# A chunked recurrence beside projections: the second group of heads one slot behind the first

**Profile.** One profiled execution on the slowest core, in us unless ns is written; L12 is line 12 of the kernel. 1 busy time (PEld: TensorE's weight loads), 2 busy tenths in 40 slices (PEclk: granted clock), 3 DMA queues, 4 the chain that ended last, 5 costly groups with the idle time before them and its releaser, 6 DMA issues. The chain is left out here.

```text
span 874.0 us, 19231 instructions
## 1 busy us (share of the span) xinstructions
PE 860.2 (98%) x7612; PEld 785.9 (90%) x7612; DVE 669.6 (77%) x996; ACT 483.4 (55%) x777; POOL 119.8 (14%) x136
## 2 busy tenths in 40 slices
PE   7999999999999999999999999999999999999998
PEld 7998888888888998898888888899999989899998
DVE  5995987777767776768877777787897686768875
ACT  5574465555544656745555554448824345456462
POOL 2002400000122000031000006660003510100010
PEclk8999999999999999999999999999999999999999
DMA  9543555554556542245555545575433443435451
GB/s 331 191 145 103 187 193 190 184 187 149 178 183 228 191 145 97 97 146 188 181 186 181 185 157 178 188 266 204 144 132 115 123 123 123 121 111 179 151 201 49
DMA packets 23410, 144.50 MB, mean 165 GB/s; under 512 B 2968, under 2 KB 3224, under 8 KB 9648
## 3 DMA queue, kind: packets, MB, share of 16 engines
q1 hardware_dynamic: 22032, 140.26, 46.8%
q0 software_dynamic: 1168, 3.23, 1.9%
q10 hardware_dynamic: 144, 0.06, 0.0%
HBM read 142.47 MB, written 1.06 MB: 164 GB/s over the span
## 5 line engine op out<-in xcount | busy, mean ns | idle before, releaser
L2159 DVE TENSOR_TENSOR lo<-raw,hi 128x1024 fp32r<-128x1024 f32 (+1 forms) x210 | 244.0, 1204 | 11.4 <-ACT hi L1544 8.3
L611 PE MATMUL ps<-X,hi 128*128 128x512 f32 x704 | 221.1, 395 | 0.0
L598 PE MATMUL ps<-X,hi 128*128 128x256 f32 x600 | 173.6, 289 | 0.1
L599 PE MATMUL ps<-X,hi 128*128 128x256 f32 x600 | 169.6, 283 | 0.0
L600 PE MATMUL ps<-X,lo 128*128 128x256 f32 x600 | 169.6, 283 | 0.0
L608 PEld LDWEIGHTS ps<-X,lo 128*128 128x128 f32 x704 | 132.0, 188 | 33.4 <-issue 2.6
L608 PE MATMUL ps<-X,lo 128*128 128x256 f32 x704 | 138.9, 279 | 1.8 <-DVE GU L2359 1.8
L1544 ACT ACTIVATE hi<-raw 128x1024 fp32r<-128x1024 f32 (+1 forms) x109 | 107.7, 988 | 25.6 <-DMA raw<-in_down 12.9
L598 PEld LDWEIGHTS ps<-X,hi 128*128 128x128 f32 x600 | 114.8, 191 | 4.1 <-issue 2.7
L599 PEld LDWEIGHTS ps<-X,hi 128*128 128x128 f32 x600 | 114.9, 192 | 0.4 <-issue 0.2
L600 PEld LDWEIGHTS ps<-X,lo 128*128 128x128 f32 x600 | 114.9, 192 | 0.0
(11 more groups left out here) (443 smaller groups left out, 1441.6 us busy)
## 6 DMA issues: line engine op xcount, KB each, us to landing
raw<-in_wide SPq DMA_DIRECT2D x106, 1024.0 KB, 4.9
raw<-in_down SPq DMA_DIRECT2D x32, 704.0 KB, 4.1
BI<-bias_table POOLq DMA_DIRECT2D x16, 128.0 KB, 4.8
raw<-in_wide SPq DMA_DIRECT2D x3, 512.0 KB, 9.4
X<-in_x SPq DMA_DIRECT2D x1, 1024.0 KB, 13.5
WG<-in_group SPq DMA_DIRECT2D x1, 768.0 KB, 16.4
out<-X SPq DMA_DIRECT2D x3, 256.0 KB, 2.4
cmask<-in_masks POOLq DMA_DIRECT2D x1, 544.0 KB, 7.0
```

Of the source, the lines that this page charges most:

```text
L598: nc.tensor.matmul(dst, wh, xh, start=first, stop=False, skip_group_check=True)
L599: nc.tensor.matmul(dst, wh, xl, start=False, stop=False, skip_group_check=True)
L611: return nc.tensor.matmul(bank, wh, x, start=False, stop=last, skip_group_check=True)
L2159: nc.vector.tensor_tensor(lo[:, s, a:b], raw[:, s, a:b], hi[:, s, a:b].bitcast(F32), ALU.subtract).then_inc(lo_ready, 1)
```

**Starting point.**

| | us |
|---|---|
| time, median of 3 runs | 875.37 (874.43 to 878.29) |
| the profiled execution | 876.02 |
| its span | 874.0 |
| TensorE (PE) busy | 860.2 |
| VectorE (DVE) busy | 669.6 |
| ScalarE (ACT) busy | 483.4 |

**Computes.**

```
u = rms_norm(h, g_pre);  cols = u @ w_in          # 6272 columns: attention, recurrence, gates
def step(state, inp):                              # 256 tokens, per head, state 64 x 64
    r_t, w_t, k_t, v_t, a_t, b_t = inp
    sa = einsum('bhvk,bhk->bhv', state, a_t)
    state = state * w_t + sa (x) b_t + v_t (x) k_t
    return state, einsum('bhvk,bhk->bhv', state, r_t)
_, y = lax.scan(step, s0, xs)
y_b = (group_norm(y) * ln_w + ln_b + bonus) * silu(z)
y_a = attention(qa, ka, va, bias) * silu(za)
merged = sigmoid(gate_a) * (y_a @ p_a) + sigmoid(gate_b) * (y_b @ p_b)
```

**Patch.** The list of slots is made anew: each group has its own list of 17 steps, and the second group's stands one slot behind the first's, so there are 18 slots. The Gram matrices that are needed later, the transposed tokens and the attention's parts are put into other slots. From the tenth slot on (counted from 0) each slot has two quarters; before, from the eleventh. In "apply" and "sa" each group now claims and fills the side banks by itself, in the same first 256 columns, and its result is copied by itself; before, both groups shared one filling of the banks (256 columns each), which was copied once both were there.

```diff
--- before.py
+++ after.py
@@ -470,15 +470,17 @@
             splits.clear()
             return got
 
-        slots = [[("grams", 0, 0)] + quarters(1) + [("grams", 1, 0)]]
-        for lvl in range(5):
-            slots += [both_groups("level_y", lvl), both_groups("level_n", lvl)]
-        slots += [both_groups("apply"), both_groups("chunks"), both_groups("scan", 2), both_groups("scan", 3),
-                  both_groups("sa") + both_groups("state"), both_groups("yt")]
-        beside = {2: [("grams", 0, 1)], 4: [("grams", 1, 1)], 6: both_groups("lv"), 8: [("grams", 0, 2)], 10: [("grams", 1, 2)]}
-        turned_in = {1: both_groups("tok", 2), 3: both_groups("tok", 3), 5: both_groups("tok", 0), 6: both_groups("tok", 1)}
-        LOGITS, TURNS, VALUES = (7, 9, 12, 14), (8, 10, 13, 15), (9, 11, 14, 16)
-        SHARE = {0: 4, 11: 2, 12: 2, 13: 2, 14: 2, 15: 2, 16: 2}
+        def recurrence(g):
+            steps = [[("grams", g, 0)]]
+            for lvl in range(5):
+                steps += [[("level_y", g, lvl)], [("level_n", g, lvl)]]
+            return steps + [[("apply", g)], [("chunks", g)], [("scan", g, 2)], [("scan", g, 3)], [("sa", g), ("state", g)], [("yt", g)]]
+
+        slots = [leading + following for leading, following in zip(recurrence(0) + [[]], [[]] + recurrence(1))]
+        beside = {3: [("grams", 0, 1)], 4: [("grams", 1, 1)], 5: both_groups("lv"), 7: [("grams", 0, 2)], 9: [("grams", 1, 2)]}
+        turned_in = {2: both_groups("tok", 2), 4: both_groups("tok", 3), 5: both_groups("tok", 1), 7: both_groups("tok", 0)}
+        LOGITS, TURNS, VALUES = (6, 8, 10, 13), (7, 9, 11, 14), (8, 10, 13, 15)
+        SHARE = {0: 4, 10: 2, 11: 2, 12: 2, 13: 2, 14: 2, 15: 2, 16: 2, 17: 2}
         for n, steps in enumerate(slots):
             share = SHARE.get(n, 3)
             second += [("mpv", VALUES.index(n))] if n in VALUES else []
@@ -1317,16 +1319,15 @@
                             r = rows_of(par)
                             last = mm(ps[b][r, q * P:(q + 1) * P], nn[r, hh, q, :], rhs[r, hh, q, :], q == 0)
                     last.then_inc(filled[b], 1)
-                if g == 0:
-                    for b in SIDE:
-                        claim(b)
+                for b in SIDE:
+                    claim(b)
                 for q in range(4):
                     for hh in range(2):
                         for par, b in enumerate(SIDE):
                             r = rows_of(par)
-                            c = slice(g * T + q * CHUNK, g * T + (q + 1) * CHUNK)
-                            last = mm(ps[b][rows_of(hh), c], rhs[r, hh, q, 0:HALF], nn[r, hh, q, :], g == 0 and q == 0)
-                            if g == 1 and hh == 1 and q == 3:
+                            c = slice(q * CHUNK, (q + 1) * CHUNK)
+                            last = mm(ps[b][rows_of(hh), c], rhs[r, hh, q, 0:HALF], nn[r, hh, q, :], q == 0)
+                            if hh == 1 and q == 3:
                                 last.then_inc(filled[b], 1)
                 mark(("apply", g), *SIDE)
 
@@ -1382,10 +1382,10 @@
                     for ctl in range(2):
                         for hh in range(2):
                             o, q = rows_of(hh), 2 * ctl + i
-                            col = g * T + q * HALF
+                            col = q * HALF
                             last = mm(ps[SIDE[hh]][rows_of(par), col:col + HALF], MATs[g][o, ctl, c, :],
-                                      ST8s[g][o, c, ctl, :], g == 0 and c < 2 and ctl == 0)
-                            if g == 1 and c == 3 and ctl == 1:
+                                      ST8s[g][o, c, ctl, :], c < 2 and ctl == 0)
+                            if c == 3 and ctl == 1:
                                 last.then_inc(filled[SIDE[hh]], 1)
                 mark(("sa", g), *SIDE)
 
@@ -2002,22 +2002,17 @@
                 nc.scalar.activation(WUs[g][:, 0, :, :], ps[b][:, :].rearrange("p (q c) -> p q c", q=4),
                                      ACT.Copy).then_inc(taken[b], 1)
                 skip(B_[g])
-                if g == 0:
-                    return
                 for par, b in enumerate(SIDE):
                     full(b)
-                    for n in range(2):
-                        last = nc.scalar.activation(MATs[n].rearrange("p l (i r) t -> p l i r t", r=2)[:, :, :, par, :],
-                                                    ps[b][:, n * T:(n + 1) * T].rearrange("p (l i t) -> p l i t", l=2, i=2),
-                                                    ACT.Copy)
-                    last.then_inc(taken[b], 1)
+                    nc.scalar.activation(MATs[g].rearrange("p l (i r) t -> p l i r t", r=2)[:, :, :, par, :],
+                                         ps[b][:, 0:T].rearrange("p (l i t) -> p l i t", l=2, i=2),
+                                         ACT.Copy).then_inc(taken[b], 1)
 
             def chunks(g):
                 skip(A_[g], B_[g])
 
             def sa(g):
-                if g == 0:
-                    skip(*SIDE)
+                skip(*SIDE)
 
             def yt(g):
                 for par, b in enumerate((B_[g], A_[g])):
@@ -2857,14 +2851,10 @@
                 dve.sem_inc(taken[b], 1)
 
             def sa(g):
-                if g == 0:
-                    return
                 for hh, b in enumerate(SIDE):
                     full(b)
-                    for n in range(2):
-                        last = nc.vector.tensor_tensor(SAOs[n][:, hh, :, :], quarters(ps[b][:, n * T:(n + 1) * T]),
-                                                       WUs[n][:, hh, :, HALF:P], ALU.add)
-                    last.then_inc(taken[b], 1)
+                    nc.vector.tensor_tensor(SAOs[g][:, hh, :, :], quarters(ps[b][:, 0:T]), WUs[g][:, hh, :, HALF:P],
+                                            ALU.add).then_inc(taken[b], 1)
 
             def yt(g):
                 skip(B_[g], A_[g])
```

**Forecast.** The prediction took TensorE, busy 98% of the span, to bound the recurrence. It summed 875.4 - 0.3 (idle time gained) + 0.7 + 0.5 (two side-bank waits) to about 876 us, and predicted 876.0 us, range 873.0 to 880.5.

**Effect.** The kernel now needs 0.99% more time.

The changed kernel took 884.0 us (median of 4 runs, 883.60 to 884.87) against 875.08 us before (median of 4, 874.43 to 878.29): the ratio is 1.0099, with a 95% interval of 1.0083 to 1.0114. It is slower by 8.9 us. The profiled execution has a span of 882.1 us against 874.0 us.

The account below looks back on a forecast made before the run.

Parts of the forecast that it names:

- TensorE bounds the recurrence, and no more than about 1.1 us can be gained from idle time: Second block's recurrence, 650 to 770 us: TensorE busy 98% of the span, 1.10 us idle in 40 us; gain at most 0.3 us.
- a gain from the even spread of VectorE's work: Recurrence slots: one step of each of two levels per slot evens VectorE's share; gain given at most 0.3 us.
- The waits ahead of the attention's transposes belong to VectorE's normalization, and the change leaves that pairing as it was: Ahead of the attention's transposes: 0.9 us of TensorE's idle time waits for VectorE's normalization; the change leaves this pairing.
- The forecast's list of waits on side banks, 0.7 and 0.5 us: Two added TensorE waits: 0.7 us at the last value product and first group's sums, 0.5 us at the first value product.
- The first value product, right behind ScalarE's gate function and the copies of the turned weights, costs perhaps 0.5 us: First value product, one slot earlier, right behind ScalarE's gate function and turned-weight copies: perhaps 0.5 us added.
- a quarter of a projection to cost TensorE the same wherever it stands: Projection quarters, two replacing three in the tenth slot and one less behind the recurrence: same TensorE cost wherever they stand.
- The first group's sums wait for the last value product, 0.7 us: Last value product opens the sums' slot; they claim its bank at once, TensorE waits for VectorE's multiplication: 0.7 us.
- The slower way, ScalarE or VectorE behind in slots seven and eight, four stalls of 1 to 2 us, about 881 us: Slots seven and eight: value products and side-bank claims stall TensorE in four places, about 881 us; slower by over 0.5%: 0.14.

**Why the prediction was wrong.**

The forecast was 876.0 us, within 873.0 to 880.5, most likely no change; the kernel took 884.0 us against 875.08 us. **The main cause is the order of ScalarE's work: at two places a gate function (silu) stands ahead of the copy that empties a PSUM bank, and TensorE needs that bank next, so it waits 2.90 and 2.91 us.** Before the change there was room for this copy; the change put the filling of the bank into the same slot as its next use. With only these gate functions moved behind the copies, and the rest of the change kept, the kernel took 876.86 us (1.0021 times the kernel before, 1.0011 to 1.0032) in place of 884.0 us (1.0099 times).

The sum, from the two traces: TensorE's idle time from 640 to 800 us grew from 1.78 to 7.31 us, that is by 5.53 us, of which the two waits are 2.90 and 2.91 us. The lower clock behind them adds 1.53 us at the first place (from the start of the attention's transposes to the value product 3.99 us; with only the two later gate functions moved, the profiled execution had the same wait at a clock of 1.00 and needed 2.46 us) and 1.14 us at the second (3.88 us from the transposes to the step "chunks", against 2.74 us with the gate functions moved). Together 8.20 us, and the span grew by 8.1 us. That the two agree so closely is partly luck: the executions differ already at the start of the span, ahead of all that the change touches. The same matmul there (the first out<-hi,H) begins at 18.77 us before and at 17.83 us after. Counted from it the difference is 9.0 us, so about 0.8 us is not in the sum; 0.3 us of that is a wait for GpSimd behind the recurrence, and the rest was not traced.

Point by point:

- *TensorE bounds the recurrence, and no more than about 1.1 us can be gained from idle time:* nothing speaks against it. No kernel here was faster than the one before, so a gain from the even spread of VectorE's work does not show.
- *The waits ahead of the attention's transposes belong to VectorE's normalization, and the change leaves that pairing as it was:* this is the step that failed. The pairing of normalization and transposes did stay, but the transposes also claim the side banks (the two PSUM banks that the attention, the turned tokens, "apply" and "sa" share), and what filled these banks last had changed. By the order in the two kernels, before the change it was in all four slots with transposes something that VectorE takes out ahead of the normalization in its own order (Gram matrices twice, logits, sums); so whoever had waited for the normalization found the bank free. Now it is the turned tokens in slot seven and "apply" of the first group in slot eleven, both filled within the same slot and both taken out by ScalarE. These are the two slots with the waits of 2.90 and 2.91 us; in slots nine and fourteen, where VectorE still takes the last content out, the transposes wait 0 and 0.19 us. The forecast's list of waits on side banks, 0.7 and 0.5 us, left out these two claims. A wait for several things is put down to the one that comes last; that it was the normalization before said nothing of whether the bank's copy would still come ahead of it.
- *The first value product, right behind ScalarE's gate function and the copies of the turned weights, costs perhaps 0.5 us:* the right neighbours, but one claim too late and too small. The function and the copies did collide, 2.90 us ahead of the transposes. When the tokens were put into an earlier slot, the collision showed where the forecast had it, at 1.38 us.
- *The later gate functions:* they were left out. They stand at the end of slot ten, ahead of the copies of "apply", and their table load and work take 2.8 us on ScalarE. Before, they ended 3.5 us before the matrices of "apply" were copied, and the side banks were not claimed again until the slot after "apply".
- *The clock:* not in the sum, which took a quarter of a projection to cost TensorE the same wherever it stands. Behind the first hole the matmuls of a quarter started 0.21 us apart in place of 0.12 us; both holes together added 2.67 us in the profiled execution, about a third of the loss.
- *The first group's sums wait for the last value product, 0.7 us:* right, it was 0.78 us in the changed kernel and 0.78 us with the gate functions moved, where 0.20 us had stood before.
- *The slower way, ScalarE or VectorE behind in slots seven and eight, four stalls of 1 to 2 us, about 881 us:* the engine and the first place were near the mark, but there were two stalls of 2.9 us, and the second was in slot eleven.

With both gate functions moved, the kernel is still slower than before by 2.3 us in the medians, and by 1.6 us in the profiled executions, counted from that matmul near the start. TensorE's idle time there is 3.00 us from 640 to 800 us, against 1.78 us before; the waits listed are 0.8 us for the normalization ahead of the third pair's transposes, 0.78 us for the last value product, and 0.3 us for the tokens. That these make up most of the rest is read from the trace; no kernel was run without them.

One thing stays open. The ratio to the kernel before was 1.0099 with both holes and 1.0021 with neither, so one hole alone should give about 1.006; moving one gate function alone gave 1.0084 (881.53 us) and 1.0091 (881.86 us), with intervals that lie above 1.006. In the traces each move takes away just its own wait (the second one leaves 0.8 us for the normalization at that place), and the profiled executions do add up: counted from the matmul near the start they are longer than before by 9.0 us with both holes, 5.4 us with only the second, 4.4 us with only the first (and no lower clock behind it), and 1.6 us with neither. What goes beyond the half thus lies in executions of which only the time and the mean clock are known: with the first hole left, they ranged from 878.96 us at a mean granted clock of 0.997 to 883.52 us at 0.991. A lower clock that lasts longer would do it, as behind the second hole in the kernel with the tokens put earlier, where it cost 2.31 us in place of 1.14 us; that it was so is not shown. Why the clock falls behind one hole and not behind the same hole in another execution was not found.

**What to carry to other kernels.**

When a producer and the next user of a PSUM bank are moved closer together, price the copy between them by everything that stands ahead of it on the copying engine's queue, and by what those instructions wait for, not by the length of the copy: here a copy of 0.58 us took 2.9 us of TensorE's time because a function ahead of it waited for another engine. Work that nobody needs soon, like a gate function, belongs behind the copies that give banks back. When a new content is put into a bank, ask which engine takes it out, and whether the next user already waits for something later on that engine. On a bound TensorE a hole of about 3 us cost between nothing and 2.3 us more in clock here, so a sum of idle times alone is a lower bound.

**What the runs showed of the hardware that was not expected.**

- After a hole of 2.9 us TensorE worked at the lower of its two clock levels until about 705.5 us in the changed kernel (the hole ended at 702.05 us; granted clock 0.51 from 702 to 704 us and 0.63 from 704 to 706 us). The Trainium skill, in "TensorE: Matmul & The Clock Gate", Part 1, says that the engine's clock has only a full and a half rate and depends on how busy the engine has been; the spacing of matmuls, 0.21 us against 0.12 us, agrees roughly with that.
- The same hole of 2.90 us, at the same place, left the clock at 1.00 in one execution of another kernel (only the later gate functions moved), and the hole of 2.91 us at the second place cost 2.31 us in clock in a third one (the tokens put earlier). The clock's price is thus not fixed: 0 to 2.3 us for one hole in these traces. It does not follow the hole's length alone either: in that third kernel a hole of 1.38 us left the clock at 1.00, and a later one of 1.18 us was followed by 0.50 from 850 to 854 us.
- A change of ScalarE's function table cost 1.28 us here and no more: the activation before it ended at about 732.67 us, the first gate function began at 733.97 us. The Trainium skill, in "ScalarE: Activation LUTs", under "What ACT_TABLE_LOAD costs", states about 1283 ns for the load, which the trace has exactly, and about 1380 ns more for a drain, which this trace does not show.
- ScalarE waited 3.13 us at one instruction, until 700.79 us, while the input of the next had been ready since 699.15 us. The Trainium skill, in "PSUM — Partial Sum Buffer", under "Engine vs sequencer instructions", calls the queues of ScalarE, VectorE and GpSimd strictly first in, first out; the trace agrees.
